# First layer's input tiles 3 to 7 and output tiles 2 to 7 multiplied in float32r halves

**Profiler page.** One profiled execution on the slowest core, in us unless ns is written; L12 is line 12 of the kernel. 1 busy time (PEld: TensorE's weight loads), 2 busy tenths in 40 slices (PEclk: granted clock), 3 DMA queues, 4 the chain that ended last, 5 costly groups with the idle time before them and its releaser, 6 DMA issues.

```text
span 368.5 us, 5849 instructions; the slowest of 8 cores (364.3 to 368.5 us)
## 1 busy us (share of the span) xinstructions
PE 342.9 (93%) x2412; PEld 280.3 (76%) x2412; DVE 163.6 (44%) x274; ACT 130.4 (35%) x221; POOL 81.1 (22%) x91
## 2 busy tenths in 40 slices
PE   1995999999599999999999999999999798999995
PEld 1994888886599999999999999999973543333331
DVE  2321111111855489888987775757126700010000
ACT  3210000007733466666666454545023521411000
POOL 0044233353500168543447000101020000000000
PEclk9998999999699999999999999999999999999999
DMA  7994979564386159999998559383999999999992
GB/s 202 295 353 117 325 202 294 167 165 133 146 256 253 64 167 306 327 341 348 260 327 307 197 173 335 126 338 116 288 317 340 345 347 343 350 341 343 348 338 94
DMA packets 19371, 96.12 MB, mean 261 GB/s; under 512 B 2272, under 2 KB 7696, under 8 KB 8592
## 3 DMA queue, kind: packets, MB, share of 16 engines
q1 hardware_dynamic: 13216, 90.91, 72.8%
q10 hardware_dynamic: 6096, 4.81, 5.6%
q0 software_dynamic: 32, 0.02, 0.0%
HBM read 91.84 MB, written 0.29 MB: 250 GB/s over the span
## 4 chain that ended last, share of the span: by engine, by line
PE 80%; DMA 6%; DVE 4%; POOL 3%; ACT 2%; ACTq 1%; issue 1%; SPq 1%; DVEq 0%; POOLq 0%
PE bank L408 28%; PE bank L419 18%; PE bank L386 15%; PE bank L410 12%; PE bank L431 4%; DMA tap_columns<-in_dw_rows 4%; DMA stack<-glu 2%; POOL diag L1062 2%; ACTq L327 1%; PE bank L578 1%; PE bank L622 1%; POOL conv L1097 1%; DVE probs L1019 1%; PE bank L596 1%; ACT w_hi L658 1%
## 5 line engine op out<-in xcount | busy, mean ns | idle before, releaser
L833 DVE TENSOR_TENSOR w_lo<-w_raw,w_hi 128x1024 fp32r<-128x1024 f32 x64 | 80.3, 1282 | 24.1 <-ACT w_hi L658 24.1
L408 PE MATMUL bank<-operand,w_hi 128*128 128x384 f32 x256 | 73.8, 362 | 0.0
L408 PE MATMUL bank<-hidden,w_hi 128*128 128x384 f32 x256 | 73.5, 360 | 0.0
L658 ACT ACTIVATE w_hi<-w_raw 128x2048 fp32r<-128x2048 f32 x32 | 61.1, 1910 | 17.3 <-PE bank L410 17.3
L410 PE MATMUL bank<-hidden,w_lo 128*128 128x192 f32 x256 | 64.3, 251 | 0.0
L410 PE MATMUL bank<-operand,w_lo 128*128 128x192 f32 x256 | 63.9, 250 | 0.0
L410 PEld LDWEIGHTS bank<-hidden,w_lo 128*128 128x128 f32 x256 | 49.0, 191 | 0.0
L410 PEld LDWEIGHTS bank<-operand,w_lo 128*128 128x128 f32 x256 | 48.8, 191 | 0.0
L408 PEld LDWEIGHTS bank<-hidden,w_hi 128*128 128x128 f32 x256 | 48.1, 188 | 0.0
L408 PEld LDWEIGHTS bank<-operand,w_hi 128*128 128x128 f32 x256 | 48.0, 187 | 0.0
L1112 POOL TENSOR_TENSOR hidden<-relu_squared,hidden 128x192 fp32r<-128x192 f32 x32 | 32.8, 1036 | 63.2 <-ACT hidden L715 63.2
(11 more groups left out here) (180 smaller groups left out, 361.6 us busy)
## 6 DMA issues: line engine op xcount, KB each, us to landing
w_raw<-in_w_all SPq DMA_DIRECT2D x63, 1024.0 KB, 9.6
w_raw_in_lo<-in_w_all SPq DMA_DIRECT2D x9, 1024.0 KB, 17.7
w_raw_in_hi<-in_w_all SPq DMA_DIRECT2D x8, 1024.0 KB, 16.1
w_raw_in_residual<-in_w_all SPq DMA_DIRECT2D x4, 1024.0 KB, 27.0
stack<-glu ACTq DMA_DIRECT2D x32, 110.0 KB, 4.6
w_raw_in_hi<-in_w_all SPq DMA_DIRECT2D x2, 512.0 KB, 8.1
residual<-in_x_t SPq DMA_DIRECT2D x2, 444.0 KB, 6.2
squares<-bias_scratch ACTq DMA_DIRECT2D x2, 384.0 KB, 7.8
```

What stands on the lines that cost most here:

```text
L408: pe.matmul(bank[:, 0:2 * W], wh[:, kk, js], operand.rearrange("p h t -> p (h t)"), start=start, stop=False)
L658: act.activation(hi_of(c)[:], raw(c)[:], ACT.Copy).then_inc(w_hi_done, 1)
L833: ins = dve.tensor_tensor(out=lo_of(c)[:, cols], in0=raw(c)[:, cols], in1=hi_of(c)[:, cols].bitcast(F32), op=ALU.subtract)
```

**Timings so far.**

| what | value |
|---|---|
| time, median of 3 runs | 371.3 us (369.62 to 371.54) |
| the profiled execution: its own time | 370.32 us |
| its span, slowest core | 368.5 us (cores 364.3 to 368.5) |
| mean granted TensorE clock of that core | 0.986 |
| busy: TensorE, VectorE, ScalarE, GpSimd | 93%, 44%, 35%, 22% |
| DMA moved | 96.12 MB, mean 261 GB/s |

**Reference program.**

```python
def conformer_conv(x, norm_g, w_in, b_in, dw, dw_b, ln_g, ln_b, w_out, b_out):
    h = rms_norm(x, norm_g)
    u = h @ w_in + b_in                      # 1024 -> 2048
    a, gate = jnp.split(u, 2, axis=-1)
    u = a * jax.nn.sigmoid(gate)
    u = lax.conv_general_dilated(            # depthwise, 31 taps, causal
        u, dw[:, None, :].astype(u.dtype), window_strides=(1,),
        padding=[(CONV_WIDTH - 1, 0)],
        dimension_numbers=("NWC", "WIO", "NWC"),
        feature_group_count=D_MODEL) + dw_b
    u = jax.nn.silu(layer_norm(u, ln_g, ln_b))
    return u @ w_out + b_out                 # 1024 -> 1024
def sq_relu_mlp(x, norm_g, w_up, w_down):
    h = rms_norm(x, norm_g)
    return jnp.square(jax.nn.relu(h @ w_up)) @ w_down
```

**Change tried.**

- The input tiles 3 to 7 and the output chunks 1 to 3 (output tiles 2 to 7) are multiplied as the MLP's are: weights split into `WH` (ScalarE) and `WL` (VectorE), the operand split into `AIN` or `YS`, products of 444 + 222 or 384 + 192 columns. The right half of each bank is copied out by ScalarE and added by VectorE.
- The stats' ones are set by VectorE instead of loaded; the consts are loaded in two parts, one of them later. Only one diagonal is built ahead of the first gate mask.
- Four chunks instead of six are sent ahead of the first stack, and one or none behind each stack; the output chunks 1 and 2 are sent ahead of output chunk 0. The last stack is sent half by ScalarE, half by the sync engine.
- Eleven products into an unused bank fill TensorE's wait in the norm.
- The ring of raw weights has eleven places.
- The splits of the MLP's first chunks move from the norm into the output tiles.

```diff
--- before.py
+++ after.py
@@ -55,8 +55,13 @@
 C_DOWN1 = C_UP1 + FF // WIDE * (KT // KW)
 CHUNKS = C_DOWN1 + HT // KW
 
-RAW_RING = 10
+RAW_RING = 11
 SPLIT_RING = 3
+
+
+PLAIN_IN = 3
+SPLIT = [c for c in range(PLAIN_IN, C_KV) if c != C_OUT]
+NTH_SPLIT = {c: n for n, c in enumerate(SPLIT)}
 EXTRA = 2
 
 _cols = dict(conv_g=KT, b_in=2 * KT, dw_b=KT, ln_g=KT, ln_b=KT, b_out=KT, attn_g=KT,
@@ -78,34 +83,28 @@
 LAG = 2
 
 
-FIRST_CHUNKS = 6
-BEHIND_STACK = (2, 1, 2, 1, 1, 1, 0, 1)
+SPLIT_AT = (None, None, 3, 5, 6, 7, 9, 10)
+FIRST_CHUNKS = 4
...
@@ -345,14 +366,14 @@
                 sp.dma_start(XIN[:, ks, :], x_t[:, ks, :]).then_inc(x_landed[q], 16)
                 sp.dma_start(raw(0)[:, q * half:(q + 1) * half],
                              w_all[0][:, q * half:(q + 1) * half]).then_inc(first_landed[q], 16)
-            sp.dma_start(CON[:], consts).then_inc(consts_landed, 16)
+
             def chunk(c):
                 before = BEFORE[c]
                 if before == "extra":
...
@@ -360,17 +381,21 @@
 
             chunk(1)
             sp.dma_start(DW[:], dw_rows).then_inc(taps_landed, 16)
+            sp.dma_start(CON[:, 4 * P:N_CONST], consts[:, 4 * P:N_CONST]).then_inc(consts_landed, 16)
             for dst, src in ((OHOT, onehot), (RELB, rel_bias)):
                 sp.dma_start(dst[:], src).then_inc(bias_landed, 16)
             for c in range(2, FIRST_CHUNKS):
                 chunk(c)
-            c = FIRST_CHUNKS
+            sent = FIRST_CHUNKS
             for m in range(KT):
+                if m == KT - 1:
+                    shifted_copies(sp, m, range(SHIFTS // 2, SHIFTS))
                 sp.wait_ge(*stacked(m))
-                for _ in range(BEHIND_STACK[m]):
+                for c in SENT[sent:sent + BEHIND_STACK[m]]:
                     chunk(c)
-                    c += 1
-            for c in range(c, CHUNKS):
+                sent += BEHIND_STACK[m]
+            sp.dma_start(CON[:, 0:4 * P], consts[:, 0:4 * P]).then_inc(turns_landed, 16)
+            for c in SENT[sent:]:
                 chunk(c)
             sp.wait_ge(y_done, 1)
             sp.dma_start(out[0:OWN, 0:WIDE // 2], OUT[0:OWN, :]).then_inc(out_done, 16)
@@ -405,9 +430,15 @@
                 view = "p (k n) -> p k n"
                 wh, wl = hi_of(c)[:].rearrange(view, k=KT), lo_of(c)[:].rearrange(view, k=KT)
                 js = slice(j * P, (j + 1) * P)
-                pe.matmul(bank[:, 0:2 * W], wh[:, kk, js], operand.rearrange("p h t -> p (h t)"), start=start,
+                width = operand.shape[2]
+                pe.matmul(bank[:, 0:2 * width], wh[:, kk, js], operand.rearrange("p h t -> p (h t)"), start=start,
                           stop=False)
-                return pe.matmul(bank[:, 0:W], wl[:, kk, js], operand[:, 0, :], start=False, stop=stop)
+                return pe.matmul(bank[:, 0:width], wl[:, kk, js], operand[:, 0, :], start=False, stop=stop)
+
+            def split_tile(c, j, bank, operands):
+                for k in range(KT):
+                    mm = split_product(bank, c, j, k, operands[k], k == 0, k == KT - 1)
+                mm.then_inc(tile_mm, 1)
 
             def rows_product(c, bank, k0, operand, last):
 
@@ -443,17 +474,27 @@
                         pe.wait_ge(ac_done, k + 1)
 
                     plain_by_k(c, [value, gate], AC, WU, first_k)
-                    pe.wait_ge(consts_landed, 16)
+                    pe.wait_ge(ones_ready, 1)
                     pe.wait_ge(sq_sum, 1)
                     pe.matmul(PS[7][:, 0:WU], ONES, SQ[:, 0, :], start=True, stop=True).then_inc(stat_mm, 1)
                     continue
-                landed(pe, c)
+                if m < PLAIN_IN:
+                    landed(pe, c)
+                else:
+                    pe.wait_ge(*split_of(c))
+                    pe.wait_ge(ain_lo, KT)
                 if m >= 2:
                     pe.wait_ge(gate_scaled, m - 1)
-                plain_tile(c, 1, gate, AC, WU)
+                if m < PLAIN_IN:
+                    plain_tile(c, 1, gate, AC, WU)
+                else:
+                    split_tile(c, 1, gate, [t[:] for t in AIN])
                 if m >= 2:
                     pe.wait_ge(value_scaled, m - 1)
-                plain_tile(c, 0, value, AC, WU)
+                if m < PLAIN_IN:
+                    plain_tile(c, 0, value, AC, WU)
+                else:
+                    split_tile(c, 0, value, [t[:] for t in AIN])
                 if m == 1:
                     pe.wait_ge(bias_landed, 32)
                     pe.matmul(PS[6][0:HEADS, 0:WINDOW], RELB[:], OHOT[:], start=True, stop=True).then_inc(bias_mm, 1)
@@ -481,17 +522,21 @@
             pe.wait_ge(ysq_done, KT)
             pe.matmul(PS[7][:, 0:W], ONES, SQ[:, KT - 1, 0:W], start=False, stop=True).then_inc(var_mm, 1)
 
+            for _ in range(FILL_NORM):
+                pe.matmul(PS[4][:, 0:W], ONES, SQ[:, KT - 1, 0:W], start=True, stop=True)
+
             for i in range(KT // 2):
                 c = C_OUT + i
                 banks = PS[2 * (i % 2):2 * (i % 2) + 2]
                 if i == 0:
                     plain_by_k(c, banks, Y, W, lambda k: pe.wait_ge(silu_done, k + 1))
                     continue
-                landed(pe, c)
+                pe.wait_ge(*split_of(c))
+                pe.wait_ge(ys_lo, KT)
                 for j in range(2):
                     if i >= 2:
                         pe.wait_ge(x_done, 2 * (i - 2) + j + 1)
-                    plain_tile(c, j, banks[j], Y, W)
+                    split_tile(c, j, banks[j], [YS[:, k] for k in range(KT)])
 
             for i in range(HT // 2):
                 c = C_UP0 + i
@@ -645,23 +691,31 @@
             act.dma_start(PAR[:], params).then_inc(params_landed, 16)
             act.preload_act_table(ACT.Sqrt)
 
+            def hi_part(c, part, parts):
+                n = NTH_SPLIT[c]
+                if part == 0:
+                    landed(act, c)
+                    if 0 < n < SPLIT_RING:
+
+                        act.wait_ge(tile_mm, used(n))
+                    elif n >= SPLIT_RING:
+                        act.wait_ge(tile_mm, used(SPLIT[n - SPLIT_RING]))
+                cols = slice(part * CHUNK // parts, (part + 1) * CHUNK // parts)
+                ins = act.activation(hi_of(c)[:, cols], raw(c)[:, cols], ACT.Copy)
+                if part == parts - 1:
+                    ins.then_inc(w_hi_done, 1)
+
             def hi_of_chunk(c):
-                if c >= C_KV:
-                    return
-                landed(act, c)
-                n = c - C_UP0
-                if n < SPLIT_RING:
-
-                    act.wait_ge(tile_mm, used(2 * n + 1))
-                else:
-                    act.wait_ge(tile_mm, used(c - SPLIT_RING))
-                act.activation(hi_of(c)[:], raw(c)[:], ACT.Copy).then_inc(w_hi_done, 1)
+                if c < C_KV:
+                    hi_part(c, 0, 1)
 
             for k in range(KT):
                 if k % (KT // 2) == 0:
                     act.wait_ge(x_landed[k // (KT // 2)], 16)
                 act.activation(SQ[:, k, :], XIN[:, k, :], ACT.Square).then_inc(sq_done, 1)
             act.wait_ge(params_landed, 16)
+            for k in range(KT):
+                act.activation(AIN[k][:, 0, :], XIN[:, k, :], ACT.Identity, scale=par("conv_g", k)).then_inc(ain_hi, 1)
             act.wait_ge(stat_mm, 1)
             act.activation(R[:], PS[7][:, 0:WU], ACT.Sqrt, scale=1.0 / D, bias=par("eps")).then_inc(root_done, 1)
             act.preload_act_table(ACT.Sigmoid)
@@ -676,9 +730,27 @@
                 act.wait_ge(yc_done, m + 1)
                 act.activation(SQ[:, m, 0:W], Y[:, m, :], ACT.Square).then_inc(ysq_done, 1)
 
+            def right_half(m, j, dst, free, done):
+                act.wait_ge(tile_mm, 2 * m + 1 + j)
+                if m > PLAIN_IN:
+                    act.wait_ge(free, m)
+                bank = PS[2 * (m % 2) + 1 - j]
+                act.activation(dst[:], bank[:, WU:2 * WU], ACT.Copy).then_inc(done, 1)
+
             for m in range(KT):
+                if m >= PLAIN_IN:
+                    right_half(m, 0, CG, gate_scaled, gate_right)
                 gate(m)
-                shifted_copies(act, m, range(SHIFTS))
+                c = SPLIT_AT[m]
+                if c is not None:
+                    hi_part(c, 0, 2)
+                if m >= PLAIN_IN:
+                    right_half(m, 1, CV, value_scaled, value_right)
+                if c is not None:
+                    hi_part(c, 1, 2)
+                shifted_copies(act, m, range(SHIFTS) if m < KT - 1 else range(SHIFTS // 2))
+                if m == PLAIN_IN - 1:
+                    hi_of_chunk(C_IN + PLAIN_IN + 1)
                 if m == LN_FIRST + LAG:
                     act.wait_ge(mean_mm, 1)
                     act.activation(MU[:], PS[6][:, 0:W], ACT.Copy, scale=1.0 / (LN_FIRST * P)).then_inc(mean_done, 1)
@@ -686,12 +758,8 @@
                     for e in range(LN_FIRST):
```

(123 more changed lines are left out.)

20 lines of the change are left out of this document (12 added, 8 removed).

**Outcome.** The kernel now needs 2.8% more time.

The changed kernel took 381.5 us (median of 4 runs, 379.7 to 382.9) against 371.4 us for the kernel before: a ratio of 1.0275, 95% interval 1.0215 to 1.0334. The forecast was 361.3 us and faster. The profiled execution had core spans of 374.1 to 379.5 us (before 364.3 to 368.5) and granted clocks of 0.970 to 0.979 (before 0.984 to 0.991).

What follows compares the result with a forecast made beforehand. The prediction took TensorE as the bound where the change acts. Its terms, 5 + 2 + 3 + 2 + 1 - 3, summed to 10 us saved, giving 361.3 us, range 357.5 to 366.5.

Steps and rivals of the forecast that it cites:

- The split product's price: Input tiles 3 to 7: 0.32 to 0.33 us a pair, 16 pairs 5.2 us against 6.21; five tiles give about 5 us.
- The start: First stack: TensorE's 4.35 us idle shrinks with one diagonal and two chunks fewer, about 3 us gained despite tile 3's split.
- The end of the convolution: No term of its own; added VectorE and ScalarE work should mostly fit behind TensorE in a tile's free time.
- The norm: Between convolution and output tiles: two weight copies taken out of ScalarE's squares give 1 us.
- The output tiles: Output chunks: 4.6 us split against 5.2 plain, three give 2 us; fill products 2 us more, less about 2 us idle.
- the wait: Output chunk 1 waits for both halves of all eight operand tiles: about 2 us of TensorE idle added.
- The term of 2 us: Output chunks: eleven fill products in the norm keep up the clock, granted at 0.76 before; 2 us gained.
- The start of the MLP: Where the MLP begins: 1 us of TensorE idle added.
- The later stages only move: Later stages are held by TensorE and move forward whole; no gain or loss of their own.
- The rival that the forecast named: ScalarE's queue of sends, splits and right-half copies delays each stack over 2.5 us a tile: 374 us; slower given 0.03.

Runs made afterwards that it cites:

- the fastest kernel: The changed kernel with the convolution's end reordered, gate 7 ahead of tile 4's centring and the chain of the residual tiles loosened: 368.3 us, ratio 0.9922.

**Why the prediction was wrong.**

The forecast was 361 us: 10 us off the 371. The changed kernel took 381.5, 10 us on top. The step that failed was the one that put the added copies, subtractions and weight splits at almost nothing, since VectorE and ScalarE have most of a tile's time free. The main cause of the outcome is the order of the work in the queues of ScalarE and VectorE at two places. At the end of the convolution, and between the output tiles and the MLP, work that the change added stands ahead of what TensorE waits for; the two stretches are 7.1 and 7.2 us longer. With all the split products kept and only the order in these queues changed, the kernel took 368.3 us against 370.8 before (ratio 0.992, 0.990 to 0.994), where the changed kernel had 1.0275. Of the 7.1 us two reorderings gave back 5.7, and of the 7.2 us loosening the chain of the residual tiles gave back 6.5.

Point by point, with stretches as means of the eight cores:

- **The split product's price: right.** 16 pairs of 444 + 222 columns were forecast at 5.2 us instead of 6.21. The trace shows starts 0.31 us apart, 5.0 us for 16 pairs and 5.2 with the last one's end. Five of them should give 5 us, and that term came out at half: the stretch gave 2.5, since tile 3 took 7.4 us from its first start to its last end where the other four took 5.3. It started at a granted clock of 0.63, behind a wait for its split weights (5.09 us on the slowest core).
- **The start: wrong.** The forecast was 3 us gained. The first stack's wait did go, and the first convolution began 2.3 us earlier, but tile 3 then waited 5.09 us for its own split. On the slowest core ScalarE took the high half at 34.3 us, right behind the sends of stack 1 and a gate, and VectorE's low half followed at 37.2, about 0.9 us after the high half was ready, as VectorE was still in a product that GpSimd's diagonal had drawn out to 2.08 us. That a split may eat some was said; it ate all, and tile 3 began 1.9 us later than before.
- **The end of the convolution: the step that failed first.** The forecast had no term here: it said that VectorE and ScalarE have most of a tile's time free, so that the added work mostly fits behind TensorE. That judged by free time per tile. Behind the last input tile TensorE has only 5.5 us of convolution to do while the last gate, value, product and stack go through ScalarE, VectorE, GpSimd and a DMA queue in series, and there the instructions ahead of them count. The stretch went from 9.0 to 16.1 us. Copying the mean ahead of the sends and splitting output chunk 2 later gave back 2.2 us; gating tile 7 ahead of a centring that waits for GpSimd gave back another 3.5. Part of the delay may be a multiplication that took 1.76 us beside a diagonal of GpSimd and 0.39 us alone, on the way to stack 6; no run took that overlap away.
- **The norm: direction right, size off.** 1 us was forecast for weight copies taken out from between the squares, 0.5 us was measured.
- **The output tiles: better than forecast, with the wait oversized.** 2 us for the clock, 2 for three split chunks, less 2 for the wait: net 2 us forecast. The stretch went from 23.4 to 20.0 us, 3.4 us less. The clock of 0.76 that the forecast gave for these tiles was of a window from 90 to 100 us, mostly ahead of them; over the tiles themselves the kernel before had 0.89, half clock for its first 5.2 us and full clock after. The term of 2 us still holds, as four chunks at full clock (4 x 5.22) are 20.9 us. Behind the fill products the first chunk took 5.44 us at full clock, though no run left them out, and the wait for the operand's halves was 0.6 us and not 2, for ScalarE's eight copies took 2.1 us together.
- **The start of the MLP: the second step that failed.** 1 us was forecast, 7.2 measured. The 1 us was given without a working and did not follow the chain: right half on ScalarE, sum and residual on VectorE, operand on ScalarE, low half on VectorE, and only then the next tile's sum. With weight copies of 1.9 and subtractions of 2.35 us in the same two queues, the last operand was complete 8.6 us after the last output product. The waits, 1.1 and 3.2 us, were followed by a stretch at a granted clock of 0.60. When one of these splits was just put behind the chain, nothing was gained (382.3 us), as TensorE then waited for that split. With ScalarE copying the next right half ahead of the operand, VectorE making each low half one tile later and the splits moved around them, the last operand came 2.3 us after the last output product, and the kernel took 368.3 us instead of 375.6. With the output half taken back the stretch was 146.9 us, as before the change, but the output tiles then took 26.4 us, and the kernel 375.4 us.
- **The later stages only move: right.** From the key/value chunk to the end both kernels need 101.2 us.

The rival that the forecast named, a queue on ScalarE that delays each stack by over 2.5 us a tile, did not come true in that form either: the starts of tiles 4, 5, 6 and 7 are 7.9, 7.9 and 8.9 us apart, the last with a sum between, where 6.21 + 2.74 us stood before. The delay came once, where the pipeline runs empty. Also tested was that fewer weights sent ahead cost the time: with six chunks instead of four ahead of the first stack the kernel took 380.0 us, and the two long stretches stayed at 15.6 and 154.0 us.

Open is the 2 us that the end of the convolution still takes more than before in the fastest kernel (11.1 against 9.0), and what an earlier split of tile 3 would bring; neither was tried. In the fastest kernel TensorE still waits 5.3 us for that split, and the product that stack 6 waits for still takes 1.94 us beside a diagonal and not 0.45. How much of the time lost is due to the lower clock, and how much to the waits alone, was not separated by a run.

**What to carry to other kernels.**

Before moving work to an engine that is 35 to 45% busy, follow the chain through its queue at the places where the bottleneck's pipeline fills or drains, instruction by instruction in program order. Instructions put ahead of the awaited one there are not hidden by the engine's idle time elsewhere; here two reorderings at such a place gave back 5.7 us. Where two engines hand a tile back and forth, let the first start tile k + 1 before it finishes tile k; here that, with the places of two weight splits moved along, was worth 7.3 us. Moving a single instruction off such a chain may only change which wait comes last.

**What the hardware showed that was not expected.**

VectorE operations that read two tensors from SBUF and start while GpSimd builds a diagonal last until about 0.2 us past its end. In the changed kernel (timeline, GpSimd, VectorE):

```profile
73.97 0.39 DVE L949 TENSOR_TENSOR value_scaled<-bank,value_right_half 128x222 f32<-128x222 f32 x1 [1.84 <-ACT value_right_half L738]
73.98 1.92 POOL L1172 TENSOR_TENSOR diag<-tap_columns,consts 128x1024 f32<-128x1024 f32 x1 [0.60 <-PE bank L462]
74.39 1.76 DVE L950 TENSOR_TENSOR value_scaled<-value_scaled,rstd 128x222 f32<-128x222 f32 x1
```

The same multiplication takes 0.39 us elsewhere. It happened on the first stack's path too, where a product of 0.45 us took 2.08 at 23.1 us; a pair of weight subtractions took 4.08 instead of 2.35 us while a diagonal was being built. The kernel before built diagonals, as at 30.4 and 74.6 us, while VectorE was idle. The Trainium skill, page "SBUF — State Buffer", section "SBUF: two separate sides", says that VectorE operations with two SBUF inputs and GpSimd share a pair of ports by an exclusive lock, held for a whole instruction. The trace agrees: the addition at 73.97 us, which reads one operand from a PSUM bank, kept its 0.39 us.

A wait of TensorE can cost more than itself: the 64 products of the last convolution tile took 5.19 us behind waits of 3.10 and 1.95 us, at a granted clock of 0.55, and those of the tile before it 2.81 us behind one of 1.77 us.
